# HGRN output projection started inside the last head; real-factor products of the S5 scan's widest levels on ScalarE

### Which function is being tuned?

```python
for layer in range(DEPTH):                       # DEPTH = 2
    if kind == 0: m = s5_mixer(h, ...)
    elif kind == 1: m = hgrn2_mixer(h, ...)
    h = layer_norm(DEEPNORM_ALPHA * h + m, ln_mix_g[layer], ln_mix_b[layer])
    f = swiglu(h, ffn_w_in[layer], ffn_w_out[layer])
    h = layer_norm(DEEPNORM_ALPHA * h + f, ln_ffn_g[layer], ln_ffn_b[layer])
...
# s5_direction: h_t = lambda_bar * h_(t-1) + B u_t (complex), y = Re(C h), by an associative scan
_, h_loc = lax.associative_scan(combine, (a_blk, bu), axis=0)
# hgrn2_mixer, end
o = rms_norm(o, norm_g)
o = o.transpose(0, 2, 1, 3).reshape(bsz, seq, MIX_WIDTH).astype(x.dtype)
o = o * jax.nn.silu(g)
return o @ w_out
```

### What was edited?

Two independent parts.

In S5, for steps 2 to 7, the products by the real factor at the tree's widest level (64 chunks up, 63 down) are made by ScalarE (`same_products`: four activations with a scale per direction and pass, into `sc1` or into a free row of `h`). VectorE's widest pass changes from eight steps to six: imaginary product and add of the backward half, of the forward half, then the two adds of ScalarE's products. It begins when the inputs of both directions are there. In ScalarE's order the products of the pass up stand ahead of the copy of the kernel's rows, those of the pass down ahead of the copy of the states, behind the copy of the projection; in the last two steps some splits change place.

In the last head of HGRN, VectorE makes the low halves of the first weight piece and of rows 0 to 5 behind its state chains; TensorE makes the products of rows 0 to 3 with that piece for token tiles 0 and 3 (24 matmuls of 512 columns) between the head's outputs and their turn. The projection's block leaves out what is done.

```diff
+HEAD_ROWS = 6
+TILES_AHEAD = (0, 3)
@@ project_and_feed
-    ROWS_DONE = 0 if natural else FIRST_ROWS
-    PIECE_DONE = 0 if natural else 4
+    ROWS_DONE = HEAD_ROWS if natural else FIRST_ROWS
+    PIECE_DONE = 4
+    tiles_of = lambda n: [tt for tt in range(4) if n or not natural or tt not in TILES_AHEAD]
...
-                        for tt in range(4):
+                        for tt in tiles_of(n):
                             project(n, at, tt, 2 * tt + dh)
...
-                if natural and n == 2 and at == 0:
-                    a.wait_ge(S["w_lo"], 4)
@@ s5_gate_block, ScalarE
+            def same_products(n, down):
+                for back in range(2):
+                    if not down:
+                        a.wait_ge(S["in_done"], 4 * n + 2 * (back + 1))
+                    done = scans_done(n + 1) - 6 if down else scans_done(n)
+                    a.wait_ge(S["scan"], done + 2 * back)
+                    x, _, of, m = scan_view(down, back)
+                    for d in range(PR):
+                        col = n * DP + PR * back + d
+                        ins = a.activation(same_view(n, back, m)[:, d, :, :], x[:, d, :, of], ACT.Copy,
+                                           scale=k.mu[:, 0, 0, col:col + 1])
+                    ins.then_inc(S["same_down" if down else "same_up"], 1)
...
+                if n >= SHARED:
+                    same_products(n, False)
+                if n == KT - 1:
+                    for kk in range(3, 6):
+                        split_y(kk)
+                    split_glu(1)
                 keep_kern_rows(n)
...
+                if n >= SHARED and n < KT - 1:
+                    same_products(n, True)
                 if n < KT - 1:
                     keep_state(n)
...
-                if n == KT - 2:
-                    for kk in range(3, 6):
-                        split_y(kk)
-                    split_glu(1)
                 if n == KT - 1:
                     split_y(6)
+                    same_products(n, True)
                     keep_state(n)
@@ s5_gate_block, VectorE
+                def halves_shared(down, ready, same_done):
+                    _, cross_f, _, add2_f = steps(0, down, slice(0, PR))
+                    _, cross_b, _, add2_b = steps(0, down, slice(PR, DP))
+                    ready()
+                    first = cross_b()
+                    v.wait_ge(S["scan"], first)
+                    first = add2_b()
+                    v.wait_ge(S["scan"], first)
+                    v.wait_ge(same_done, 2 * (n - SHARED) + 1)
+                    first = cross_f()
+                    v.wait_ge(S["scan"], first)
+                    first = add2_f()
+                    v.wait_ge(S["scan"], first)
+                    for back in range(2):
+                        if back:
+                            v.wait_ge(same_done, 2 * (n - SHARED) + 2)
+                        x, to, _, m = scan_view(down, back)
+                        v.tensor_tensor(x[:, :, :, to], x[:, :, :, to], same_view(n, back, m), ALU.add
+                                        ).then_inc(S["scan"], 1)
+                        last = link.step()
+                    return last
...
-                last = halves(False, lambda d: v.wait_ge(S["in_done"], 4 * n + 2 * (d + 1)))
+                if n < SHARED:
+                    last = halves(False, inputs_in)
+                else:
+                    last = halves_shared(False, lambda: inputs_in(1), S["same_up"])
@@ hgrn_block, TensorE
+            def project_ahead():
+                t.wait_ge(E["g_kept"], 2 * HEADS)
+                t.wait_ge(E["early_lo"], 1)
+                hi, lo = (a.rearrange("p (k c) -> p k c", c=HALF) for a in (k.first[:, :], k.hi0[:, :]))
+                for kk in range(4):
+                    t.wait_ge(E["row_lo"], kk + 1)
+                    for tt in TILES_AHEAD:
+                        for m, (x, w) in enumerate(((k.aT_hi, hi), (k.aT_hi, lo), (k.aT_lo, hi))):
+                            t.matmul(ps[:, 2 * tt, :], x[:, kk, tt * P:(tt + 1) * P], w[:, kk, :],
+                                     start=(kk == 0 and m == 0), stop=False)
...
+                else:
+                    project_ahead()
                 turn_o(n)
@@ hgrn_block, VectorE
+            def next_piece_lo():
+                v.wait_ge(E["early_hi"], 1)
+                v.tensor_tensor(k.hi0[:, :], k.early, k.first[:, :].bitcast(F32), ALU.subtract).then_inc(E["early_lo"], 1)
+
+            def next_row_lo(kk):
+                v.wait_ge(E["row_hi"], kk + 1)
+                v.tensor_tensor(k.aT_lo[:, kk, :], h[:, kk, :], k.aT_hi[:, kk, :].bitcast(F32), ALU.subtract
+                                ).then_inc(E["row_lo"], 1)
...
+                else:
+                    next_piece_lo()
+                    for kk in range(HEAD_ROWS):
+                        next_row_lo(kk)
```

More of the change, by code:

```diff
@@ L1427, in s5_gate_block @@
         "y_hi", "y_lo", "y_lo_last", "glu_loaded0", "glu_loaded1", "glu_hi0", "glu_hi1", "glu_lo0", "glu_lo1", "unit", "gated", "mixed", "early",
-        "row_free", "next_x_hi", "next_w_hi", "next_lo")}
+        "same_up", "same_down", "row_free", "next_x_hi", "next_w_hi", "next_lo")}
     u_scr, k_scr, y_scr = (nc.dram_tensor("s5_scratch_" + n, (P, c), F32, kind="Internal").ap()
@@ L1438, in s5_gate_block, with scans_done, scan_fw, scan_view @@
     SCAN = 4 * (2 * LV - 1) + 2 * 4
-    SCAN_FW, SCAN_BW = SCAN - 3, SCAN
-    XT = 2 * NT
+    SHARED = 2
+    SCAN_LESS = 4
+    def scans_done(n):
+        return n * SCAN - SCAN_LESS * max(n - SHARED, 0)
+    def scan_fw(n):
+        return scans_done(n + 1) - (1 if n >= SHARED else 3)
+    XT = 2 * NT
+    def scan_view(down, back):
+        m = NC // 2 - (1 if down else 0)
+        to = slice(2, None, 2) if down else slice(1, None, 2)
+        of = slice(1, 1 + (m - 1) * 2 + 1, 2) if down else slice(0, (m - 1) * 2 + 1, 2)
+        x = ps[:, 4 + 2 * back:6 + 2 * back, :].rearrange("p b (d q c) -> p (b d) q c", d=2, q=2)
+        return x, to, of, m
+    def same_view(n, back, m):
+        return (row(n) if back else sc1)[:, 0:PR * 2 * m].rearrange("p (d q c) -> p d q c", d=PR, q=2)
     def row(n):
@@ L1952, in keep_state @@
                     if m % 2 == 0:
-                        a.wait_ge(S["scan"], n * SCAN + (SCAN_BW if m else SCAN_FW))
+                        a.wait_ge(S["scan"], scans_done(n + 1) if m else scan_fw(n))
                     a.activation(state[:, 2 * m:2 * m + 2, :, 1:NC + 1].rearrange("p a b c -> p (a b) c"),
@@ L1992, in gates @@
                     else:
-                        a.wait_ge(S["scan"], KT * SCAN)
+                        a.wait_ge(S["scan"], scans_done(KT))
                     a.activation(gate[half][:, :], ps[:, GLU_BANKS[n % 4][half], :], ACT.Sigmoid,
@@ L2200, in scan @@
             def scan(n):
-                link = Steps(S["scan"], n * SCAN)
+                link = Steps(S["scan"], scans_done(n))
                 def steps(lv, down, dps):
@@ L2255, in whole @@
                     return add2()
-                last = halves(False, lambda d: v.wait_ge(S["in_done"], 4 * n + 2 * (d + 1)))
+                inputs_in = lambda d: v.wait_ge(S["in_done"], 4 * n + 2 * (d + 1))
+                if n < SHARED:
+                    last = halves(False, inputs_in)
+                else:
+                    last = halves_shared(False, lambda: inputs_in(1), S["same_up"])
                 if n == 1:
@@ L2268, in scan @@
                 v.wait_ge(S["scan"], last)
-                last = halves(True, lambda d: None)
+                if n < SHARED:
+                    last = halves(True, lambda d: None)
+                else:
+                    last = halves_shared(True, lambda: None, S["same_down"])
                 v.wait_ge(S["scan"], last)
-                assert link.n == SCAN
+                assert link.n == scans_done(n + 1) - scans_done(n)
             v.memset(b_pair[:, :, :, :, :], 0.0).then_inc(S["pads"], 1)
@@ L2452, in hgrn_block @@
         "level_moved", "level_kept", "k_passed", "k_turned", "k_turned_kept", "kv_done", "states_kept", "o_done", "o_squared",
-        "o_normed", "o_turned", "o_kept", "early", "early_hi", "k_copied", "k_advanced")}
+        "o_normed", "o_turned", "o_kept", "early", "early_hi", "early_lo", "row_hi", "row_lo", "k_copied", "k_advanced")}
     OUTS = HG_OUTS
@@ L2859, in _ @@
                 a.wait_ge(E["o_kept"], 2 * (n + 1))
-                split_hi(a, k.aT_hi[:, n, :], h[:, n, :])
+                split_hi(a, k.aT_hi[:, n, :], h[:, n, :]).then_inc(E["row_hi"], 1)
                 if n < HLV - 1:
```

### Where does the old version spend its time?

One profiled execution on the slowest core, in us unless ns is written; L12 is line 12 of the kernel. 1 busy time (PEld: TensorE's weight loads), 2 busy tenths in 40 slices (PEclk: granted clock), 3 DMA queues, 4 the chain that ended last, 5 costly groups with the idle time before them and its releaser, 6 DMA issues. The chain is left out here.

```text
span 2606.2 us, 39853 instructions
## 1 busy us (share of the span) xinstructions
PE 2477.1 (95%) x12860; PEld 2072.2 (80%) x12860; DVE 1907.1 (73%) x3133; ACT 899.6 (35%) x1456; POOL 716.7 (28%) x553
## 2 busy tenths in 40 slices
PE   7787899999999999999999999997899999999997
PEld 5676778788888888878888888886687888887886
DVE  8899557778777768865666776666677777785887
ACT  3233342433333355422232223323124333333641
POOL 4798511333333400001111111112024333331000
PEclk9999899999999999999999999998999999999999
DMA  4334413166766697531101011000405667667863
GB/s 148 86 110 111 116 61 118 57 184 200 225 210 197 201 327 243 194 113 41 33 25 40 24 40 32 24 24 17 162 13 153 214 194 225 213 196 264 296 209 125
DMA packets 442289, 355.97 MB, mean 137 GB/s; under 512 B 30273, under 2 KB 376513, under 8 KB 438465
## 3 DMA queue, kind: packets, MB, share of 16 engines
q1 hardware_dynamic: 442176, 354.52, 43.6%
HBM read 296.31 MB, written 58.13 MB: 136 GB/s over the span
## 5 line engine op out<-in xcount | busy, mean ns | idle before, releaser
L2597 PE MATMUL ps<-aT_hi,w_hi 128*128 128x512 f32 x624 | 250.7, 402 | 4.3 <-DVE hg_q_raw L2876 2.5
L2547 POOL TENSOR_TENSOR w_lo<-w_raw_plain,w_hi 128x1024 fp32r<-128x1024 f32 x38 | 90.9, 2401 | 575.8 <-ACT w_hi L62 575.8
L2597 PE MATMUL ps<-aT_hi,w_lo 128*128 128x512 f32 x624 | 245.2, 393 | 0.0
L2597 PE MATMUL ps<-aT_lo,w_hi 128*128 128x512 f32 x624 | 243.8, 391 | 0.0
L625 PE MATMUL ps<-aT_hi,hgo_w_sets 128*128 128x512 f32 x640 | 202.8, 393 | 0.0
L625 PE MATMUL ps<-aT_hi,s5o_w_sets 128*128 128x512 f32 x640 | 202.8, 393 | 0.0
L1297 POOL TENSOR_TENSOR s5o_w_sets_plain<-s5o_w_sets_plain 128x512 f32<-128x512 f32 x80 | 112.3, 1405 | 213.4 <-DMA s5o_w_sets_plain<-in_ffn_w_in_dram 213.4
L1297 POOL TENSOR_TENSOR hgo_w_sets_plain<-hgo_w_sets_plain 128x512 f32<-128x512 f32 x80 | 111.4, 1394 | 212.0 <-DMA hgo_w_sets_plain<-in_ffn_w_in_dram 212.0
L625 PEld LDWEIGHTS ps<-aT_hi,hgo_w_sets 128*128 128x128 f32 x640 | 120.3, 188 | 26.4
L625 PEld LDWEIGHTS ps<-aT_hi,s5o_w_sets 128*128 128x128 f32 x640 | 120.2, 188 | 26.3
L2597 PEld LDWEIGHTS ps<-aT_hi,w_hi 128*128 128x128 f32 x624 | 117.4, 188 | 27.4 <-DVE hg_q_raw L2876 2.9
(11 more groups left out here) (445 smaller groups left out, 6191.8 us busy)
## 6 DMA issues: line engine op xcount, KB each, us to landing
s5o_w_sets_plain<-in_ffn_w_in_dram SPq DMA_DIRECT2D x168, 256.0 KB, 3.3
hgo_w_sets_plain<-in_ffn_w_in_dram SPq DMA_DIRECT2D x168, 256.0 KB, 3.3
w_raw_plain<-in_hg_w_in_dram SPq DMA_DIRECT2D x40, 512.0 KB, 4.0
aT_hi_plain<-in_ffn_w_out_dram SPq DMA_DIRECT2D x64, 256.0 KB, 4.5
s5o_w_sets_plain<-in_ffn_w_in_dram SPq DMA_DIRECT2D x96, 128.0 KB, 2.9
hgo_w_sets_plain<-in_ffn_w_in_dram SPq DMA_DIRECT2D x96, 128.0 KB, 2.8
s5o_hidden<-s5o_home_plain SPq DMA_DIRECT2D x11, 1024.0 KB, 6.6
hgo_hidden<-hgo_home_plain SPq DMA_DIRECT2D x11, 1024.0 KB, 6.9
```

The costliest lines, as they stand in the source:

```text
L2547: g.tensor_tensor(w_lo[b][:, :, :], w_raw[b][:, :, :], w_hi[b][:, :, :].bitcast(F32), ALU.subtract).then_inc(E[f"w_lo_done{b}"], 1)
L2597: ins = t.matmul(ps[:, half, :], w[b][:, kk, :], x[:, kk, cols], start=(kk == 0 and q == 0), stop=(kk == KT - 1 and q == 2))
```

### How fast was the old version?

| | before |
|---|---|
| median of 3 runs | 2612.97 us |
| the profiled execution's own time | 2607.99 us |
| its span in the trace | 2606.2 us |
| TensorE (PE) busy | 2477.1 us, 95% |
| VectorE (DVE) busy | 1907.1 us, 73% |
| ScalarE (ACT) busy | 899.6 us, 35% |
| GpSimd (POOL) busy | 716.7 us, 28% |
| mean granted TensorE clock | 0.982 |

### What was predicted before the run?

The prediction took VectorE's S5 scans, delayed by ScalarE's copies awaiting TensorE, and the last head's TensorE chain and projection start as bounds: 2613 + 11 - 8 = 2616 us, expected between 2604.0 and 2624.0.

### Faster or slower?

The kernel needs nearly the same time, 0.22% more.

| | before | after |
|---|---|---|
| median of 11 runs on one chip | 2611.36 us | 2617.23 us |
| lowest to highest | 2607.22 to 2614.67 | 2614.18 to 2620.11 |
| the profiled execution's own time, its span | 2607.99, 2606.2 us | 2617.23, 2615.4 us |
| VectorE (DVE) busy | 1907.1 us | 1901.0 us |
| ScalarE (ACT) busy | 899.6 us | 926.2 us |

The ratio is 1.0022, with a 95% interval of 1.0013 to 1.0030: slower by 5.8 us. The last two rows say where, from one traced execution of each kernel: the program is 19.3 us late behind the scans and 10.0 us late behind the first part of the projection.

A forecast was written before the change was run, and what follows sets the result against it.

The forecast's parts named there:

- The step that the two parts pull apart: Whole change: the S5 scans lose an estimated 11 us, the last head of HGRN gains 8 us.
- The step that VectorE saves about 1 us per pass and 2.1 per scan: S5 widest passes: six dependent steps of about 0.7 us take 4.2, 1 us less per pass, 2.1 per scan.
- The step that the pass down ends 3.5 us late in step 5: S5 pass down: ScalarE's products wait behind the projection's copy, so the pass ends at 244.0 instead of 240.5.
- The term of about 13 us lost in steps 2 to 5: S5 scans 2 to 5: each has the copy ahead and delays add, 13 us; less 2.1 for scan 6, 11 lost.
- The wait for chunk inputs that the prediction put at nothing: S5 scans: VectorE never waits in the scan shown; no loss was counted for chunk inputs.
- The last head, forecast as 8 us gained: Last head of HGRN: 5.8 us of products moved, start 1.9 earlier, slow products save 1.3, second piece takes 1 back.
- its slow first products: Start of the projection behind the last head: slow first products save an estimated 1.3 us more.
- The way to the other side: S5 copies' chain starts relative to earlier work, delays don't add: about 2 us lost against 8 gained, 2607 us; no chance given.
- TensorE runs unbroken behind the scans and only starts later: Behind the S5 scans: TensorE runs without breaks and only starts later; the S5 loss is counted at 11 us.
- Its likeliest case, within 0.2%: Whole kernel: time within 0.2% of before, chance 0.40.
- the second likeliest: Whole kernel: slower than before, chance 0.38; faster by over 0.2% had 0.22.

### Why the prediction held, and where its sizes were off

In S5, each of eight steps scans 128 channels on VectorE with a pass up and a pass down a tree; "scan 6" is the scan of step 6, and the chunk inputs are the 64 small products by which TensorE fills the banks that a scan works on. The products moved to ScalarE are those by the real factor at the widest level, in steps 2 to 7.

**Main cause.** The kernel is slower because ScalarE, in its program order, reaches the offloaded products of the pass down only behind the copy of the next projection, for which it must wait for TensorE, while VectorE stands still. With the same instructions and only those products moved ahead of that copy (and, in step 2, those of the pass up ahead of another copy and a weight split), the kernel took 2600.94 us instead of 2617.23: that order alone, with what followed from it, cost 16 us (the two were timed on different occasions; by their ratios to the kernel before, 0.9959 and 1.0022, it is 16.5). The S5 part alone, as written, cost 14.5 us (2626.66 against 2612.2), the head part alone gained 9.5 (2602.70).

- *The step that the two parts pull apart, S5 a loss and the last head a gain.* Right, and they add: 14.5 lost and 9.5 gained leave 5.0 by medians; 5.8 were measured for both together.
- *The step that VectorE saves about 1 us per pass and 2.1 per scan.* Right where nothing holds the pass: with the products moved forward the six steps from 233.27 to 237.43 take 4.2 us where the eight took 5.2, and scans 4, 5 and 6 start 28.0 us apart (186.83, 214.86, 242.88) where they were 30.2 apart.
- *The step that the pass down ends 3.5 us late in step 5.* Nearly right: VectorE waited 4.31 us for the products, and from the start of the copy to the scan's end it was 4.44 us (251.73 to 256.17) where the prediction had 4.0. The small activations were mis-sized: taken as 0.18 us apart from two kernel-row copies at 0.16, they came about 0.25 apart (four from 252.22, the next four from 253.21). These have a scale column; why they are slower was not tested.
- *The term of about 13 us lost in steps 2 to 5, 3.5 a step.* Too small, and step 2 is where. Scans 3 to 7 started 8.5, 10.5, 13.6, 17.0 and 17.9 us late. Of the first 8.5 us 0.3 came from before step 2, so step 2 cost 8.2 us; steps 3 to 5 added 2.0, 3.1 and 3.4. Scan 6 then ended 14.8 us late (285.5 instead of 270.7), where 11 were forecast. The 3.5 was read in step 5, where before the change the copy of the projection started 0.5 us ahead of the scan's end. In step 2 it started 5.6 us behind it (151.93 against 146.32), and the lateness came by the path to the next scan. Of the two pairs of rows the first is from the kernel before, the second from the one after:

```profile
153.16 3.71 PE L1773 MATMUL ps<-s_u_grp,s_min_plain 128*64 128x128 f32 x64 [1.27 <-ACT s_state L1954]
155.23 0.69 DVE L2216 TENSOR_TENSOR s_scan_t<-ps,s_mu 128x512 f32<-128x512 f32 x1 [2.44 <-PE ps L1773]
```

```profile
156.95 6.62 PE L1791 MATMUL ps<-s_u_grp,s_min_plain 128*64 128x128 f32 x64 [4.73 <-ACT s_state L1985]
163.68 0.69 DVE L2256 TENSOR_TENSOR s_scan_t<-ps,s_mu 128x512 f32<-128x512 f32 x1 [1.56 <-PE ps L1791]
```

  The chunk inputs of scan 3 began 3.8 us later, because ScalarE's copies of the states did. They took 2.9 us longer at a lower TensorE clock (granted 0.54 from 157.0 to 163.5, against 1.00 before), behind an idle time of 4.73 us instead of 1.27. And the scan now begins only when the inputs of both directions are there, where it had begun 1.6 us ahead of their end.
- *The wait for chunk inputs that the prediction put at nothing.* VectorE waited 0.81 and 1.32 us for them ahead of scans 5 and 6, where it had not waited. That is the slow clock again: they took 5.9 and 6.4 us there, and in the kernel with the products moved forward, with the same passes, they took 3.71 and VectorE waited for none ahead of scans 4, 5 and 6. Ahead of scan 7 the wait belongs to the new pass itself: 5.76 us, and 6.80 with the products moved forward, against 2.58 for the forward inputs before.
- *The wait in the pass up of step 2, which the prediction missed.* There the products stood behind a copy and a weight split, and VectorE waited 6.89 us. The pass down of the same step then waited 7.66 us for a copy that TensorE delivered at the old time (152.26 against 151.93), so the first wait was swallowed by the second.
- *The last head, forecast as 8 us gained.* 9.5 measured. The 24 moved products and the added subtractions lie in idle time as forecast, and the terms came out: 24 products at 0.23 us are 5.6 us (5.8 forecast); the projection's start came 2.0 us sooner behind the head's result (1.9); its slow first products, an estimate for which the prediction gave no row, took 1.4 us less (1.3); the second weight piece took 0.9 back (1). What the sum didn't have: from the first state chain on, the last head's result was ready 2.0 us sooner (20.5 us instead of 22.5). Of these, 1.3 us are that the squares began 12.8 us after ScalarE's last work instead of 14.1, since TensorE's clock rose 2.9 us into the head's output products instead of 5.5; and the turns of the result ran at the full clock. All three kernels with the head part show 12.8 to 12.9 us and both without it 14.1, but nothing ahead of these products differs on TensorE. Single traces of one program differ as much elsewhere: projection products of S5 that started at 129.0 us behind the same idle time reached the full clock after 2.9 us in the kernel before and after 5.8 in the one with the head part alone. So the cause of the 1.3 us stays open, chance included.
- *The way to the other side, that the delays don't add.* They did, as the scans' starts show.
- *TensorE runs unbroken behind the scans and only starts later.* It doesn't run unbroken: in the kernel before it waited 11.0 us in all for VectorE in HGRN's trees of levels, and it was busy for 22.1 of the 40 us from 1800 to 1840. What the sum took from it holds all the same: with the S5 part alone the gates started 15.0 us later than with S5 as before, and the whole kernel took 14.5 us more.

The 5.8 us measured against the 3 forecast is thus two sizes taken too small, by the medians the S5 loss by 3.5 us and the head's gain by 1.5, and they partly cancel. The intervals are wide for such a claim: 11.0 to 20.1 us for the S5 loss, 6.3 to 12.8 for the head's gain, so 8 lies well inside and 11 at the edge. That 2616.0 lies 1.2 us from the 2617.23 measured is in part luck: the forecast started from 2613 us, and the kernel before took 2611.36 in the runs compared. Its likeliest case, within 0.2%, was just missed: the kernel is 0.22% slower, the case that it held the second likeliest.

How long TensorE idles in the last head also shows in its clock. Windows of the kernel before and after (us, busy us of each engine, then the granted clock, the DMA share and GB/s); each pair lies on the turn of the head's result and on the projection's first products:

```profile
1834.00:1837.00 3.00, 1.94 (x8) 1.53 (x8) 1.40 (x3) 0.00 (x0) 0.00 (x0) 0.50 0.00 0
1838.90:1841.90 3.00, 2.94 (x7) 2.40 (x8) 3.00 (x4) 0.00 (x0) 0.00 (x0) 0.50 1.02 395
```

```profile
1852.00:1855.00 3.00, 1.11 (x9) 0.90 (x9) 1.91 (x4) 0.00 (x0) 0.00 (x0) 1.00 0.00 0
1855.00:1858.00 3.00, 3.00 (x13) 2.45 (x14) 0.00 (x0) 0.00 (x0) 0.00 (x0) 1.00 0.62 160
```

Before, TensorE had been idle for 6.8 us ahead of the turns of the head's result, and these and the first products ran at 0.50 of full speed, the lower of its two levels (1.2 GHz). With the 24 products in that gap it was idle for 1.20 us, and both ran at 1.00 (2.4 GHz): products in 3 us went from 7 to 13. The other traces show the same: the turns take 1.09 us in both further kernels with the head part and 1.97 in the one without it. The Trainium skill, page "TensorE: Matmul & The Clock Gate", "Part 1: The HAM clock gate", says that "the default state is throttled, and activity releases the throttle"; this trace agrees, with 0.50 behind the idle stretch against 1.00 behind the filled one.

### What carries over to other kernels?

Work handed to an engine with idle time must be judged by where it stands in that engine's order, not by its busy share: ScalarE was busy 35% of the time, and the S5 part still cost 14.5 us, because an in-order wait for a third engine stood ahead of the products. Look up the last instruction ahead of the new one, and what that one waits for; if it waits for a third engine, place the new work ahead of it, and expect a delay inside a loop of engines to be handed from step to step. Read such a delay in every step before multiplying it: one step cost 8.2 us here and the others 2.0 to 3.4. Filling a gap of TensorE ahead of a dense stretch paid twice here, by the work moved (5.6 us) and by the clock at which the stretch starts (1.4 us); a gap that grows costs clock in the same way.

### What was not expected of the hardware?

- Activations of 128 x 126 elements from PSUM with a scale column came 0.25 us apart (four in 1.13 us, 361 to 384 ns each in step 5), while copies of 128 x 112 without one came 0.16 us apart at 0.26 us each.
- TensorE's longer idle time cost clock as well: the 64 small products of chunk inputs took 3.71 us in the kernel before ahead of scan 6 (granted clock 1.00 from 241.2 to 244.9), and 6.38 us in the kernel after (0.57 from 256.4 to 262.8), after an idle time of 4.73 us instead of 1.27.
- Two single executions of the same S5 program reached the same instruction 2.7 us apart (329.7 and 332.4 us), and the start of the last head's state chain, with nothing changed ahead of it, 5.3 us apart (1814.15 and 1819.44), as much as the effect that was to be explained.
